# The last stage of an encoder block: each of 16 groups keeps its split activations in another layout

### What is the reference?

```python
def block(tb):
    qry = (tb @ w_q).reshape(PEER_BLOCK, PEER_HEADS, 2, PEER_HALF)
    s = jnp.einsum('thpd,pkd->thpk', qry, sub_keys)
    ...
    gates = jax.nn.softmax(top.astype(jnp.float32), axis=-1)
    z = jnp.einsum('thed,td->the', expert_u[eidx], tb)
    act = (gates * jax.nn.gelu(z.astype(jnp.float32))).astype(tb.dtype)
    return jnp.einsum('the,thed->td', act, expert_v[eidx])
```

### Which lines change?

Each group g of the last stage has a layout (e, m, two, shift) of its own: a tile is cut into pieces of e tokens, m tiles are interleaved, successive pieces alternate between two halves of the tile if two is 2, and the group's tiles start shift elements into their region. (NT, 1, 1, shift) is a plain row of 352 tokens. Even groups use one half of `x_split_o`, odd ones the other. The views that ACT and DVE write through follow the layout. As the views now differ by group, the loops over pairs of groups on the tensor and scalar queues are unrolled in the program; the loop over the blocks of a group on the tensor queue stays.

```diff
@@ -87,6 +87,9 @@
 Z_KEEP = 2 * GJ
 Z_OUT = NB_E - Z_KEEP
 D_GATE, D_LAST = 70, NB_E - 7
+HALF_O = 6336
+O_LAYOUT = [(NT, 1, 1, 0), (NT, 1, 1, 16), (NT, 1, 1, 8), (4, 2, 1, 0), (8, 2, 1, 0), (16, 2, 1, 0), (32, 2, 1, 0), (4, 4, 1, 0),
+            (8, 4, 1, 0), (16, 4, 1, 0), (4, 8, 1, 0), (8, 8, 1, 0), (4, 16, 1, 0), (16, 1, 2, 0), (4, 1, 2, 0), (16, 4, 2, 0)]
 NEXT_TILES = [[0, 1], [2], [3], [4], [5], [6], [7], []]
 
 
@@ -248,8 +251,7 @@
     HG = place("h_rows", [P, KT, P], F32, r1 + 8 * GJ * NT)
     (OUT, ACC), e13 = lay(r2, [("out_sums", [P, KT, N3], F32), ("v_sums", [P, D], F32)])
     assert e13 <= dd
-    (XSO, VG1, VG2), e13 = lay(xh_at, [("x_split_o", [P, (2 * KT + TILES - 1) // TILES, 2, ROWS, TILES, PIECE], F32R),
-                                       ("v_row1", [P, D], F32), ("v_row2", [P, D], F32)])
+    (XSO, VG1, VG2), e13 = lay(xh_at, [("x_split_o", [P, 2, HALF_O], F32R), ("v_row1", [P, D], F32), ("v_row2", [P, D], F32)])
     assert e13 <= raw_at
 
     groups = (2 * KT + TILES - 1) // TILES
@@ -263,8 +265,16 @@
     def x_s(kk, lo, n=T):
         return piece_tile(XS, kk, lo, n)
 
-    def x_o(kk, lo):
-        return piece_tile(XSO, kk, lo, NT)
+    def x_o(g, jj, lo):
+        e, m, two, shift = O_LAYOUT[g]
+        t = 2 * jj + lo
+        at_ = shift + t // m * m * NT
+        x = XSO[:, g % 2, at_:at_ + m * NT].rearrange("p (i j m e) -> p m j i e", i=two, m=m, e=e)
+        return x[:, t % m, :, :, :]
+
+    def in_o(g, a):
+        e, m, two, shift = O_LAYOUT[g]
+        return a.rearrange("p (j i e) -> p j i e", i=two, e=e)
 
     def in_pieces(a):
         return a.rearrange("p (j i e) -> p j i e", i=2, e=PIECE)
@@ -276,7 +286,7 @@
     N_EARLY = sum(row_free(k) < KT for k in range(KT))
 
     def tile_free(kk):
-        end = 4 * 2 * ROWS * PIECE * TILES * ((2 * kk + 1) // TILES + 1)
+        end = 4 * NT * (2 * kk + 2)
         return (TILES * ((end - 1) // (4 * T * TILES)) + TILES - 1) // 2 + 1
 
     (ZG1,), e14 = lay(dd + 2 * row, [("z_group1", [P, GJ, NT], F32)])
@@ -1140,7 +1150,7 @@
             pe.wait_ge(z_out, NB_E - 1)
             pe.wait_ge(g_ev, 2 * Z_GATE + 4)
 
-            def out_block(n, u, par):
+            def out_block(n, u, g):
                 pe.wait_ge(w_lo, n + (O1 + 3))
                 pe.wait_ge(evac_v, 2 * n + (104 - 2))
                 for k in range(2):
@@ -1149,15 +1159,15 @@
                     for jj in range(GJ):
                         wcol = slice(jj * 256 + k * P, jj * 256 + k * P + P)
                         m = mm3(o_bank[u][k][:, 0:NT], WH[u][:, wcol], WL[u][:, wcol],
-                                x_o(GJ * par + jj, 0), x_o(GJ * par + jj, 1), jj == 0, jj == GJ - 1)
+                                x_o(g, jj, 0), x_o(g, jj, 1), jj == 0, jj == GJ - 1)
                 m.then_inc(w_used, 1)
 
-            def out_group(gg, par):
-                pe.wait_ge(x_lo, 80 + 8 * par + 8 + 16 * gg)
+            def out_group(g):
+                pe.wait_ge(x_lo, 80 + 8 * g + 8)
                 pe.sem_inc(turns[2], 1)
                 with pe.Fori(0, 4) as m_:
                     for u in range(2):
-                        out_block(16 * gg + 8 * par + 2 * m_ + u, u, par)
+                        out_block(8 * g + 2 * m_ + u, u, g)
 
             def x_flush():
                 pe.wait_ge(vg_use, v_uses(XP - 1) + 1)
@@ -1169,21 +1179,19 @@
 
             for g in range(4):
                 if g < X_FLUSH // 8:
-                    out_group(g // 2, g % 2)
+                    out_group(g)
                 else:
                     pe.wait_ge(x_lo, 80 + 8 * g + 8)
                     pe.sem_inc(turns[2], 1)
                     for r in range(8):
-                        out_block(8 * g + r, r % 2, g % 2)
+                        out_block(8 * g + r, r % 2, g)
                         if 8 * g + r == X_FLUSH:
                             x_flush()
-            with pe.Fori(2, KEYS // GJ // 2 - 1) as gg:
-                for par in range(2):
-                    out_group(gg, par)
-            out_group(7, 0)
+            for g in range(4, 15):
+                out_group(g)
             pe.wait_ge(x_lo, 80 + KEYS)
             for r in range(8):
-                out_block(120 + r, r % 2, 1)
+                out_block(120 + r, r % 2, 15)
                 if r == 1:
                     pe.wait_ge(vg_use, v_uses(PAIRS))
                     pe.wait_ge(ax_add, 1)
@@ -1561,13 +1569,13 @@
                 gelu_kept(n)
 
 
-            def act_hi(par, jj, cnt, sem_, free):
-                act.wait_ge(act_rdy, cnt)
+            def act_hi(g, jj, sem_, free):
+                act.wait_ge(act_rdy, 8 * g + jj + 1)
                 act.wait_ge(sem_, free)
-                act.activation(x_o(GJ * par + jj, 0), in_pieces(ZG[par][:, jj, :]), ACT.Copy).then_inc(x_hi, 1)
+                act.activation(x_o(g, jj, 0), in_o(g, ZG[g % 2][:, jj, :]), ACT.Copy).then_inc(x_hi, 1)
 
             for jj in range(GJ):
-                act_hi(0, jj, jj + 1, x_free, 4 * (KT - 1) + tile_free(jj))
+                act_hi(0, jj, x_free, 4 * (KT - 1) + tile_free(jj))
             gelu_kept(NB_E - 1)
             for s in range(2):
                 act.wait_ge(z_st[s], 8 * Z_OUT)
@@ -1596,7 +1604,7 @@
                     if not (tail and r >= 6):
                         hi2(O1 + 8 * par + r - u, 16 * gg, u)
                     for jj in NEXT_TILES[r] if more else []:
-                        act_hi(1 - par, jj, 16 * gg + (8 * par + 8 + jj + 1), w_used, 16 * gg + (O1 + 8 * par + 2))
+                        act_hi(2 * gg + par + 1, jj, w_used, 16 * gg + (O1 + 8 * par + 2))
                     if load and r == 1:
                         act.wait_ge(x_lo, 16 * gg + (8 * par + 88))
                         group_load(act, 2 * gg + (par + 2), par, zg_ld, gg_ld)
@@ -1609,7 +1617,7 @@
                         act.activation(rsB[:, N3:T], A[4][:, 0:P], ACT.Sqrt, bias=col[:, EPSC, 0:1], scale=1.0 / D
                                        ).then_inc(ts_root, 1)
 
-            with act.Fori(0, 7) as gg:
+            for gg in range(7):
                 ogroup(gg, 0, True, False, True)
                 ogroup(gg, 1, True, False, True)
             ogroup(7, 0, True, False)
@@ -2231,16 +2239,16 @@
                 z3 = ZG[par][:, jj, :].rearrange("p (c t) -> p c t", t=CH)
                 dve.tensor_tensor(z3, z3, GG[par][:, :, jj * CH:jj * CH + CH], ALU.mult).then_inc(act_rdy, 1)
 
-            def product_lo(par, jj, x0):
-                dve.wait_ge(x_hi, x0 + jj + 1)
-                dve.tensor_tensor(x_o(GJ * par + jj, 1), in_pieces(ZG[par][:, jj, :]), x_o(GJ * par + jj, 0).bitcast(F32),
+            def product_lo(g, jj):
+                dve.wait_ge(x_hi, 80 + 8 * g + jj + 1)
+                dve.tensor_tensor(x_o(g, jj, 1), in_o(g, ZG[g % 2][:, jj, :]), x_o(g, jj, 0).bitcast(F32),
                                   ALU.subtract).then_inc(x_lo, 1)
 
             for jj in range(GJ):
                 product(0, 0, jj)
             z_scale(NB_E - 2, 0, None)
             for jj in range(GJ):
-                product_lo(0, jj, 80)
+                product_lo(0, jj)
             z_scale(NB_E - 1, 1, None)
             dve.wait_ge(o_ld, 16 * 6)
             dve.memset(ACC[:, :], 0.0).then_inc(vg_use, 1)
@@ -2283,7 +2291,7 @@
                     if not (tail and r >= 6):
                         lo(O1 + n + 2, r % 2)
                     for jj in NEXT_TILES[r] if more else []:
-                        product_lo(1 - par, jj, 8 * g + 88)
+                        product_lo(g + 1, jj)
                     if n == X_FLUSH:
                         x_flushed()
                     for p in v_due(n):
```

### Where does the old version spend its time?

How to read it: one execution, slowest core, us unless ns; L and a number is a source line. 1 busy time by engine, 2 the same in 40 slices (tenths; PEclk the granted TensorE clock), 3 DMA queues, 4 the chain that set the end, 5 groups by cost and what they waited for, 6 DMA issues and landing times. The chain is left out here.

```text
span 4281.2 us, 66086 instructions
## 1 busy us (share of the span) xinstructions
PE 4220.8 (99%) x24994; PEld 3891.0 (91%) x24994; DVE 3370.4 (79%) x3918; ACT 1387.6 (32%) x1596; POOL 953.6 (22%) x848
## 2 busy tenths in 40 slices
PE   7999999999999999999999999999999999999998
PEld 6888888989989888888789999999999999999998
DVE  5776766888888845555898988977786989999996
ACT  4222222222222233123223666623333323333332
POOL 1212221100100020011121333344441222222223
PEclk9999999999999999999999999999999999999999
DMA  6888897798888996989844998999997989999995
GB/s 225 304 296 304 294 312 254 254 286 288 288 286 291 308 329 219 310 288 340 291 163 151 346 351 347 366 384 376 376 366 278 353 331 371 371 382 379 372 366 196
DMA packets 395180, 1326.29 MB, mean 310 GB/s; under 512 B 29472, under 2 KB 202528, under 8 KB 279360
## 3 DMA queue, kind: packets, MB, share of 16 engines
q1 hardware_dynamic: 298352, 892.67, 60.2%
q0 software_dynamic: 62224, 391.99, 23.3%
q10 hardware_dynamic: 34496, 40.37, 2.7%
HBM read 1130.49 MB, written 328.53 MB: 341 GB/s over the span
## 5 line engine op out<-in xcount | busy, mean ns | idle before, releaser
L1215 ACT ACTIVATE w_hi<-w_raw 128x2048 fp32r<-128x2048 f32 x432 | 826.2, 1913 | 1582.8 <-PE bank L878 1408.8
L1658 DVE TENSOR_TENSOR w_lo<-w_raw,w_hi 128x2048 fp32r<-128x2048 f32 x432 | 997.6, 2309 | 247.8 <-ACT w_hi L1215 244.7
L876 PE MATMUL bank<-x_split,w_hi 128*128 128x352 f32 (+1 forms) x3072 | 1063.1, 346 | 15.2 <-DVE w_lo L1658 14.6
L877 PE MATMUL bank<-x_split,w_hi 128*128 128x352 f32 (+1 forms) x3072 | 1060.9, 345 | 0.0
L878 PE MATMUL bank<-x_split,w_lo 128*128 128x352 f32 (+1 forms) x3072 | 1056.5, 344 | 0.0
L876 PE MATMUL bank<-x_hi,w_hi 128*128 128x264 f32 (+1 forms) x2688 | 863.8, 321 | 1.2 <-DVE kT L1707 1.2
L877 PE MATMUL bank<-x_lo,w_hi 128*128 128x264 f32 (+1 forms) x2688 | 862.8, 321 | 0.0
L878 PE MATMUL bank<-x_hi,w_lo 128*128 128x264 f32 (+1 forms) x2688 | 862.6, 321 | 0.0
L877 PE MATMUL bank<-x_split_o,w_hi 128*128 128x352 f32 x2048 | 657.0, 321 | 0.0
L876 PE MATMUL bank<-x_split_o,w_hi 128*128 128x352 f32 x2048 | 655.2, 320 | 0.8 <-DVE z_group L2089 0.8
L878 PE MATMUL bank<-x_split_o,w_lo 128*128 128x352 f32 x2048 | 654.5, 320 | 0.0
(11 more groups left out here) (333 smaller groups left out, 4186.9 us busy)
## 6 DMA issues: line engine op xcount, KB each, us to landing
v_rows<-v_blocks SPq DMA_DIRECT2D x128, 1024.0 KB, 10.5
w_raw<-u_blocks SPq DMA_DIRECT2D x128, 1024.0 KB
w_raw<-v_blocks SPq DMA_DIRECT2D x128, 1024.0 KB
w_raw<-w_proj SPq DMA_DIRECT2D x112, 1024.0 KB
u_raw_a<-u_blocks SPq DMA_DIRECT2D x99, 1024.0 KB, 8.4
u_rows<-u_turned_a SPq DMA_DIRECT2D x396, 256.0 KB, 5.6
g_scratch<-g_chunk SPq DMA_DIRECT2D x11, 2048.0 KB, 11.2
z_scratch<-z_stage POOLq DMA_DIRECT2D x112, 176.0 KB
```

The costliest lines, as they stand in the source:

```text
L876: pe.matmul(dst, whi, xhi, start=start, stop=False)
L877: pe.matmul(dst, whi, xlo, start=False, stop=False)
L1215: act.activation(WH[s][:, :], RAW[s][:, :], ACT.Copy).then_inc(w_hi, 1)
L1658: dve.tensor_tensor(WL[s][:, :], RAW[s][:, :], WH[s][:, :].bitcast(F32), ALU.subtract).then_inc(w_lo, 1)
```

### How long did it take before?

| | us |
|---|---|
| time, median of 2 (4275.41 to 4278.19) | 4276.8 |
| span of the profiled execution | 4281.2 |
| TensorE busy (matmuls) | 4220.8 (99%) |
| TensorE busy (weight loads) | 3891.0 (91%) |
| VectorE busy | 3370.4 (79%) |
| ScalarE busy | 1387.6 (32%) |
| last stage, first to last matmul on `x_split_o` | 3284.3 to 4263.9 |

### What was predicted before the run?

It took TensorE's pace to bound the last stage: 0.8 us a group for plain-row reads in 13 groups, +10 us, gave about 4287 us, and 3 us for far 4-token pieces led to 4290 us, range 4274 to 4335.

### What happened to the run time?

Run time went up by 1.4%.

The changed kernel takes 4336.9 us (4333.8 to 4340.0) against 4276.8 us: a ratio of 1.0137 with a 95% interval of 1.0121 to 1.0154, 60 us more.

What follows compares the result with a forecast made beforehand.

Steps and rivals of the forecast that it cites:

- TensorE's pace alone sets the last stage: Last stage: TensorE busy throughout at full clock, about 61 us a group; VectorE second, busy 58.4 of 62 us.
- the change adds no wait: Last stage: no matmul, element, wait on data or transfer added or removed; only addresses of moving reads and ACT's and DVE's writes change.
- a plain row is 2.1 ns a matmul dearer than the old pieces: Last stage's moving reads: 3.0 ns dearer at 512 columns, so about 2.1 ns at 352, 0.8 us a group.
- interleaved pieces without the two halves (groups 3 to 12) cost the same as plain rows: Last stage: the plain-row price holds for all 13 groups without alternating halves, +10 us, about 4287 us.
- 3 us added for the far ones: Last stage: allowance of 3 us for pieces of 4 tokens lying far apart, for which no profile row existed.
- the tail: Strongest way to slower by over 2%: slow reads of 4-token pieces in the last stage, about 4430 us; chance 0.10.
- The feared 237 ns for all five groups of 4-token pieces: Last stage: those five groups read half as slowly again, 237 ns a matmul, adding 5 x 30 us, about 4430 us.
- the last three groups, with two alternating halves, stay as they are: End of the last stage: these three groups keep their old time, adding nothing to the +10 us.
- unrolled code is free: Last stage's queues: unrolling costs nothing, as the already unrolled fourth group has 387 matmuls in 61 us, the looped pace.

Runs made afterwards that it cites:

- the sweep: Last stage's matmuls alone on constants, other engines quiet, as in the earlier small kernel but with other steps, half distances and row pitches: 158.0 to 242.4 ns a matmul.

### Why was the prediction wrong?

It said 4290 us (4274 to 4335), within 2% of before; measured were 4336.9 us against 4276.8 us, a ratio of 1.0137 (1.0121 to 1.0154). The main cause: TensorE's own read of its moving operand is slower at certain steps between pieces. A step is the distance from one piece of a tile to the next, in elements of 4 bytes. In the changed kernel a matmul takes 174.9, 190.4 and 197.6 ns in the groups with pieces of 4 tokens at 32 elements, 8 at 64 and 4 at 64, against 158.1 ns in the kernel before; those three groups are 34.0 of the 57.8 us that the last stage lost. A small kernel with only these matmuls and all other engines quiet gave 175.1, 190.5 and 198.4 ns.

- That TensorE's pace alone sets the last stage, and that the change adds no wait: right. TensorE is busy through all of the slow groups at a granted clock of 1.00, and VectorE's work in a group stayed near 57.5 us, with a median of 519 ns for a write in the new layouts and 517 before.
- That a plain row is 2.1 ns a matmul dearer than the old pieces (16 tokens, three tiles interleaved, alternating between two halves 2304 bytes apart), sized from 512-column matmuls of earlier stages: right. It was 1.9 ns (160.0 for 158.1), 2.2 us for the three groups.
- That interleaved pieces without the two halves (groups 3 to 12) cost the same as plain rows, with 3 us added for the far ones: this is the step that failed. Groups 4 to 12 cost 46.4 us, not about 10. Some of those layouts are as good as plain rows (8 tokens at 32 elements, 159.5 ns), and three are 15 to 38 ns worse. The rows it was worked out from hold no such steps: only plain rows and one favourable interleaving (three tiles), which were taken to stand for all.
- That the tail hangs on 4-token pieces: wrong in its reason. 8 tokens at a step of 64 elements took 190.5 ns and 4 tokens at 68 elements 160.6. In the kernel, 9, 9 and 18 tiles interleaved in place of 8, 8 and 16 brought the three worst groups to 61.6 to 62.0 us and the time to 4308.3 us: small pieces are harmless at a fitting step. The feared 237 ns for all five groups of 4-token pieces did not come; they took 160.0 to 197.6 ns.
- That the last three groups, with two alternating halves, stay as they are: wrong, a second term put at nothing. They lost 10.2 us. Their halves lie 704 and 2816 bytes apart in place of 2304, and their steps are 16, 4 and 64 elements in place of 48. Both can count. With all groups back at pieces of 16 in three tiles, but the halves 2112 bytes apart, the kernel took 4300.8 us, 24 us more than before. Yet halves 2816 bytes apart took 158.0 ns at the old step of 48 and 165.7 at the step of 64, and at a step of 16 five distances from 704 to 1024 bytes all took 164.5 to 166.7 ns, so in the groups at those two steps it is the step that counts more.
- That unrolled code is free, since the fourth group, unrolled in the kernel before too, has 387 matmuls in 61 us: right, but not for that reason. 32 of the 387 are narrow ones of 32 columns, so the count says nothing of the pace, and the whole group lasted 65.9 us. With the unrolled loops and exactly the old layout the kernel took 4276.8 us, a ratio of 0.9994 (0.9984 to 1.0003).

The rivals fell. With the layouts in reverse order the slow groups moved along (76.0 and 73.1 us in groups 4 and 5), so it was neither the place in the stage nor the data. In the small kernel VectorE, ScalarE and transfers at up to 393 GB/s beside the matmuls changed no layout's time by more than 0.4 ns; GpSimd was not tried there. The Trainium skill, on the page "SBUF — State Buffer" in the section "Who interferes with whom", gives TensorE read ports of its own, two of them, one for the moving operand and one for the weights; the runs agree as to the other engines, with 30.34 us for 192 matmuls on the old pieces quiet and loaded. Weights of a quarter of the width left the slow layouts slow (196.5 ns for 198.4); they moved other layouts by up to 3.4 ns, so the two reads were not wholly independent here.

The same page of the Trainium skill, in the section "Door 1: The DMA port swizzle", says of 16-byte cachelines that accesses staying in a line run at full bandwidth if a line is hit at least twice, and that each access crossing to a new line pays a penalty. The runs don't bear this out for these reads. With 2 of every 4 elements read, two hits in each line, a matmul took 311.0 ns at full clock, and with 1 of every 16, a new line each time, no more (299.7 ns at a mean granted clock of 0.97). And lines read whole, 4 tokens each, took anything from 160.0 to 219.9 ns by their step alone, though they change lines equally often; here the measurement decides.

Left open is the rule behind the steps. Pieces of 4 tokens took 160.6 ns at 68 elements and 198.3 at 64, but also 219.9 at 24, so "no power of two" is not it. No run shows what in the read makes one step slow and its neighbour fast.

### What carries over to other kernels?

Where TensorE sets the pace, the layout of the moving operand is worth a measurement of its own: the same 352 columns, in pieces of four tokens or more, took between 158 and 242 ns by the addresses alone. The engine looks 99% busy either way; the distance between starts tells of it, while the mean listed duration of a matmul only rose from 321 to 331 ns. Measure the exact step and distance that will be used, with the matmuls alone, for halves 192 bytes closer cost 24 us here. Such a measurement held in the full kernel within 0.8 ns for the layouts in their first order; with the order reversed, two layouts were off by 1.1 and 2.0 ns. One favourable interleaving in a trace says nothing about the next. Look too at what kinds of matmul a count holds before working out a pace from it.

### What did the runs show of the hardware?

- For pieces of 16 tokens at a step of 48 elements, alternating between two halves beat plain rows only at some distances: 158.0 to 158.1 ns at 576, 640 and 704 elements, 159.4 at 560, but 162 to 163 at 528, 544, 592 and 608. Without the two halves these pieces took 161.7 ns, and plain rows 160.0. The start of each triple of tiles moves with the distance in these runs.
- Four-element pieces at a step of 66 elements, of which every other one doesn't start on 16 bytes, were the slowest of the sweep, 242.4 ns at full clock; the neighbour at 68 took 160.6. It is the only step tried that isn't a multiple of 16 bytes.
- The granted clock fell while TensorE was never idle, in the one run that had such slow reads. After a stretch of 2 tokens at a step of 4 elements (311.0 ns a matmul) at full clock, 2 tokens at a step of 64 ran at a mean granted clock of 0.57, most of it at half, the level of 1.2 GHz; its 392 ns a matmul therefore says nothing of the read alone. The clock came back early in the next stretch, which read 1 token of every 16 elements at 299.7 ns a matmul. Below are the 16-token pieces at a step of 48 without halves, and these three. Columns are start, end, length, PE, PEld, DVE, ACT, POOL, clock, DMA:

```profile
664.11:695.15 31.04, 31.04 (x194) 31.04 (x193) 0.00 (x0) 0.00 (x0) 0.00 (x0) 1.00 0.00 1
695.15:754.87 59.72, 59.72 (x195) 39.86 (x193) 0.00 (x0) 0.00 (x0) 0.00 (x0) 1.00 0.00 0
754.87:830.20 75.33, 75.33 (x194) 58.22 (x193) 0.00 (x0) 0.00 (x0) 0.00 (x0) 0.57 0.00 0
830.20:887.75 57.55, 57.55 (x194) 40.38 (x192) 0.00 (x0) 0.00 (x0) 0.00 (x0) 0.97 0.00 0
```
